# First weight slab in two column halves, with the value products of four tiles in a pass per half

### Which function is being tuned?

```python
h = rmsnorm(x, norm_g)                   # 2048 x 1024
p = h @ w_in                             # 1024 x 3584: a_val, a_glu, a_gate, q, k, v, b_gate
y_a = conv_branch(a_val, a_glu) * silu(a_gate)        # 512 wide
y_b = diff_attention(rope(q), rope(k), v) * silu(b_gate)   # 4 heads, 512 wide
out = rmsnorm(x + concat(y_a, y_b) @ w_out, final_norm_g)
```

### What does the change do?

The value slab is stored in HBM as two halves of 256 columns, each contiguous per partition, and loaded by two transfers with a semaphore each. TensorE makes the products of tiles 0 to 3 with the first half, then those with the second half; tiles 4 to 15 are done whole as before. ScalarE takes the row sums five tiles ahead, not three. The thresholds of the other slabs' semaphores move by one load of slot 0.

```diff
-    SLAB_VALUE = [16, 16, 16, 32, 32, 32, 48]
+    SLAB_VALUE = [0, 16, 16, 16, 32, 32, 32]
...
+        def v_half(t, h):
+            for dt in range(8):
+                ins = pe.matmul(PA[:, t, h * 256:(h + 1) * 256], lhsT=hT[:, dt, t * 128:(t + 1) * 128],
+                                rhs=wsl[:, 0, dt, h * 256:(h + 1) * 256], start=(dt == 0), stop=(dt == 7),
+                                skip_group_check=True)
+            if h == 1:
+                ins.then_inc(s_pj, 1)
+
         transpose_x(0)
-        for t in range(NT):
+        for t in range(4):
+            transpose_x(t + 1)
+            pe.wait_ge(s_hT, t + 1)
+            if t == 0:
+                pe.wait_ge(d_wv[0], 16)
+            v_half(t, 0)
+        pe.wait_ge(d_wv[1], 16)
+        for t in range(4):
+            v_half(t, 1)
+        for t in range(4, NT):
             if t + 1 < NT:
                 transpose_x(t + 1)
             pe.wait_ge(s_hT, t + 1)
-            if t == 0:
-                pe.wait_ge(d_w[0], SLAB_VALUE[0])
             tm_group(t, 0, t)
...
-        for t in range(3):
+        for t in range(5):
             row_sum(t)
         for t in range(NT):
-            if t + 3 < NT:
-                row_sum(t + 3)
+            if t + 5 < NT:
+                row_sum(t + 5)
...
-        load_slab(0)
+        for h in range(2):
+            pool.dma_start(out=wsl[:, 0, :, h * 256:(h + 1) * 256],
+                           in_=w_in[0, :, h * 2048:(h + 1) * 2048].rearrange("p (dt c) -> p dt c", dt=8)).then_inc(
+                               d_wv[h], 16)
...
-    return np.ascontiguousarray(
-        np.stack([w[:, list(c)].reshape(8, 128, 512).transpose(1, 0, 2).reshape(128, 4096) for c in cols]))
+    slabs = [w[:, list(c)].reshape(8, 128, 512).transpose(1, 0, 2) for c in cols]
+    slabs[0] = slabs[0].reshape(128, 8, 2, 256).transpose(0, 2, 1, 3)
+    return np.ascontiguousarray(np.stack([s.reshape(128, 4096) for s in slabs]))
```

More of the change, by code:

```diff
@@ L123, in build @@
     d_x = [sem("d_x%d" % i) for i in range(NT)]
+    d_wv = [sem("d_wv%d" % i) for i in range(2)]
     d_w = [sem("d_w%d" % i) for i in range(3)]
```

### Where does the old version spend its time?

The page is one execution under the profiler, slowest core; times in us unless marked ns, Lnnn a source line. Parts: engine busy times, 40 slices in busy tenths (PEclk is TensorE's granted clock), DMA queues, the critical chain, the costliest instruction groups (busy, mean ns, idle before and its releaser), DMA issues.

```text
span 610.0 us, 13390 instructions; the slowest of 8 cores (603.7 to 610.0 us)
## 1 busy us (share of the span) xinstructions
PE 565.0 (93%) x4850; PEld 305.8 (50%) x4880; DVE 244.7 (40%) x402; ACT 372.1 (61%) x497; POOL 178.9 (29%) x186
## 2 busy tenths in 40 slices
PE   0799999999999799989899999999999999989994
PEld 0354444444434244334466666666666666654331
DVE  1575212003667887494522222222222222226566
ACT  2564111333222122574499999999999999965333
POOL 2222000005997665330003333333222222220000
PEclk9999999999999799999799999999999999999998
DMA  8967944403000180002640000000000000007884
GB/s 161 294 205 134 222 69 94 81 23 70 1 1 2 21 118 1 1 2 78 155 81 2 2 3 2 3 3 1 3 2 3 2 2 3 2 8 238 255 283 182
DMA packets 14670, 42.84 MB, mean 70 GB/s; under 512 B 2832, under 2 KB 6928, under 8 KB 13328
## 3 DMA queue, kind: packets, MB, share of 16 engines
q1 hardware_dynamic: 11056, 30.40, 16.2%
q0 software_dynamic: 3264, 11.54, 11.9%
q10 hardware_dynamic: 288, 0.07, 0.0%
HBM read 43.04 MB, written 8.39 MB: 84 GB/s over the span
## 4 chain that ended last, share of the span: by engine, by line
PE 45%; ACT 35%; issue 7%; DMA 6%; DVE 5%; ACTq 1%; POOL 0%; SPq 0%; DVEq 0%; POOLq 0%
ACT Eb L419 33%; PE PA L192 22%; PE PA L199 7%; PE PB L245 6%; PE PA L344 4%; DMA out<-rbuf 4%; DMA xf<-x 3%; DVE rbuf L601 1%; PE PA L280 1%; PE PB L280 1%; PE PB L208 1%; DVE cT L545 1%; PE PB L169 1%; PE PB L309 1%; ACTq L418 1%
## 5 line engine op out<-in xcount | busy, mean ns | idle before, releaser
L419 ACT ACTIVATE Eb<-PA 128x1024 bf16<-128x1024 f32 x256 | 235.7, 1121 | 2.3 <-PE PA L293 2.1
L309 PE MATMUL PB<-Vg,Eb 128*128 128x129 bf16 x2048 | 162.1, 223 | 0.3 <-ACT Eb L419 0.3
L309 PEld LDWEIGHTS PB<-Vg,Eb 128*128 128x128 bf16 x2048 | 117.6, 98 | 55.0 <-issue 54.9
L192 PE MATMUL PA<-hT,wsl 128*128 128x512 bf16 x628 | 142.4, 379 | 0.7
L293 PE MATMUL PA<-QT,KT 64*128 64x256 bf16 x1024 | 101.7, 273 | 3.0 <-DVE hT L553 2.6
L192 PEld LDWEIGHTS PA<-hT,wsl 128*128 128x128 bf16 x640 | 62.2, 98 | 75.1 <-issue 0.6
L566 DVE RECIPROCAL small<-PB 128x4 f32<-128x4 f32 x32 | 5.8, 183 | 159.3 <-PE PB L309 151.2
L199 PE MATMUL PA<-wsl,hT 128*128 128x512 bf16 x249 | 59.5, 387 | 8.0 <-ACT Gt L409 3.1
L679 POOL TENSOR_TENSOR at_t<-at_o 128x512 f32<-128x512 f32 x16 | 16.6, 1040 | 153.1 <-DVE at_o L574 153.1
L344 PE MATMUL PA<-wout,hT 128*128 128x512 bf16 x250 | 56.1, 379 | 3.5 <-DVE rbuf L595 3.1
L293 PEld LDWEIGHTS PA<-QT,KT 64*128 64x128 bf16 x1024 | 36.5, 94 | 31.8 <-issue 5.1
(11 more groups left out here) (77 smaller groups left out, 513.1 us busy)
## 6 DMA issues: line engine op xcount, KB each, us to landing
xf<-x SPq DMA_DIRECT2D x32, 512.0 KB, 8.3
out<-rbuf SPq DMA_DIRECT2D x16, 512.0 KB, 5.1
wsl<-w_in POOLq DMA_DIRECT2D x7, 1024.0 KB, 10.5
u<-uT SPq DMA_DIRECT2D x32, 64.0 KB, 4.7
wpw<-w_pw POOLq DMA_DIRECT2D x4, 512.0 KB, 12.7
wout<-w_out POOLq DMA_DIRECT2D x1, 2048.0 KB, 16.3
cosT<-c_cos SPq DMA_DIRECT2D x1, 1024.0 KB, 16.1
sinT<-c_sin SPq DMA_DIRECT2D x1, 1024.0 KB, 24.2
```

The lines of the kernel that those rows point to most:

```text
L192: ins = pe.matmul(PA[:, g % 4, :], lhsT=wsl[:, slot, dt, col * 128:(col + 1) * 128], rhs=hT[:, dt, tc * 512:(tc + 1) * 512], start=(dt == ...
L309: ins = pe.matmul(PB[:, 2 * st + q2, j * 256:j * 256 + 129], lhsT=Eb[:, g % 3, j, kp * 256 + q2 * 128:kp * 256 + (q2 + 1) * 128], rhs=Vg[: ...
L419: act.activation(out=Eb[:, g % 3, :, :], in_=PA[:, 2 * (g % 2):2 * (g % 2) + 2, :], func=AF.Exp, scale=0.125).then_inc(s_e, 1)
```

### How long did it take before?

| | |
|---|---|
| time, median of 3 runs | 612.62 us (611.45 to 612.66) |
| the profiled execution: its own time | 611.87 us |
| its span, slowest core (all: 603.7 to 610.0) | 610.0 us |
| PE busy | 565.0 us (93%) |
| ACT busy | 372.1 us (61%) |
| DVE busy | 244.7 us (40%) |
| POOL busy | 178.9 us (29%) |

### What was expected?

The slab's arrival was taken to decide: second half at about 40 us, then 3.8 us and 12 tiles of 2.19 us, ending the pass near 70 instead of 57.5, 12 us more, about 625; predicted 624 us, range 608.5 to 628.

### What happened to the run time?

The edit cost 2.5% of the run time.

The changed kernel took 627.85 us in the median, against 612.08 us for the kernel before timed beside it: a ratio of 1.0253, 95% interval 1.0233 to 1.0273. Medians here are over all executions and ratios over fast ones, because in a slow one, as the changed kernel's fourth of 699.27 us, the cores of one die show a lower granted clock; its other three have a median of 627.59 us. It is slower by about 15.5 us (627.59 - 612.08). Its profiled execution took 628.1 us, with a span of 627.0 us on the slowest core (619.2 to 627.0 over all).

The account below looks back on a forecast made before the run.

Parts of the forecast that it names:

- Turns, packet for packet: DMA queues while slab and x load together: served alternately by packet, 32 slab against 34 x, now with 2048 slab packets.
- The second half's arrival: First value slab's load: first half lands at about 27 us, second, as x runs out, at about 40.
- price of a turn: DMA engines, slab beside x: 0.23 us per x packet plus 0.09 per small slab packet, 20 us per half.
- What remains after the second half: TensorE's value pass after 40 us: 3.8 us of second halves and 12 tiles of 2.19 us, ending near 70 us.
- The stages behind move along: Stages after the value pass: shift with its later end, 12 us more, to about 625 us.
- Row sums further ahead: Value pass, row sums taken earlier: can return at most about 1.5 us.
- The way to the other side: Slab load: bunched packets, halves by 15 and 22 us, steady TensorE work 3 to 4 us sooner, 609 us; faster 0.28.

### Why was the prediction right, and which term was too small?

The prediction was 624 us, in a range of 608.5 to 628, and named the mechanism that the runs confirm. The measured time lies close to the upper end.

**The main cause is that the first slab's packets became sixteen times as many and had to take turns with x.** Stored as 256 columns beside 256 others, a half is written in runs of 512 B, so the slab needs 2,048 packets instead of 128. While x loads, the DMA engines serve both queues packet for packet: 153 of the slab and 149 of x from 12 to 14 us in the changed kernel. The two halves were there at 28.46 and 44.01 us, where the whole slab was used at 18.57 us before. TensorE waited 12.77 us and 8.04 us for them, the value pass (the products of the sixteen tiles of x with this slab) ended at 74.44 us instead of 57.50, and what follows took 552.6 us against 552.5. Three runs show that this is the cause:
- with the halves in long runs, all else of the change kept, the ratio to the kernel before was 0.9987 (0.9959 to 1.0015) instead of 1.0253;
- with the short runs alone, in the kernel before, it was 1.0394 (1.0360 to 1.0429);
- with the short runs kept but x tiles 5 to 15 issued after the slab, TensorE made the second halves from 25.69 us and not 44.01, and the ratio was 1.0119 (1.0087 to 1.0151), for the next slab was late there, with a wait of 4.43 us.

**Turns, packet for packet (right).** The prediction read this from the kernel before, where 32 slab packets went beside 34 of x in 2 us, and carried it over to packets of 512 B. The Trainium skill, "DMA: Bandwidth & Descriptors", section "Queues, rings and completion order", says that an engine goes round the queues that have work and drains a whole packet, typically 9 to 17 descriptors, from one before it switches. The trace agrees on the turns, by 153 against 149; the counts do not show how many packets make one turn. The same page gives 512 B under "Specifications" as the least size for line rate. The trace agrees in the main for a queue that is alone: the 512 B packets moved 0.59 MB in 4 us with x held back, and packets of 8 KB for the next slabs moved 0.75 MB in 4 us (52 to 56 us of the kernel before). The size does not help a queue that shares its engines with larger packets.

**The second half's arrival (too early).** This is the term that was mis-sized. The prediction put the halves at about 27 and 40 us; TensorE had them at 28.5 and 44.0. Two errors stand in it. Its price of a turn, 0.23 us for x and 0.09 us for the slab, was too high: from 8 to 28 us they cost 0.786 x 20 us x 16 / 1353 = 0.19 and 0.260 x 20 us x 16 / 1272 = 0.07, together 0.25. By its own price, 20 us a half from a start at 7.5 us, the second half would have come at 47.5 us; it put 40, as x would run out, and gave no sum for that. What it left out is how far the ends of one load lie apart. TensorE waits until the load's semaphore has all sixteen increments, as many as there are DMA engines. In the trace the first half's came from 22.57 to 28.32 us, 25.1 in the mean, and the second half's from 36.54 to 43.87 us, 39.4 in the mean. With the measured price the prediction's sum gives 7.5 + 128 x 0.25 = 39.5 us for 128 slab packets on each engine, which is the mean, and the last increment came 4.5 us behind it. So the 40 was the time of the mean, and it was luck that a price too high and a step without a sum met there. The 4.0 us from 40 to 44.0 are most of the difference between 12 us forecast and 16.9 us measured at the end of the pass.

**What remains after the second half (right).** It was put at 3.8 us of second halves and 12 tiles of 2.19 us, 30.1 us in all; it took 74.44 - 44.01 = 30.4 us.

**The stages behind move along (right).** The 16.9 us at the end of the pass came out as 15.5 us in time.

**Row sums further ahead, worth at most 1.5 us (the pass gained more, the kernel lost).** In the kernel before with the row sums five tiles ahead and nothing else changed, tiles followed at 2.17 us instead of 2.29, and from the second tile's product on the pass took 32.2 us instead of 34.5, medians of the eight cores. But TensorE then waited 4.30 us for the next slab on the slowest core, and the kernel took 615.16 us, ratio 1.0056 (1.0025 to 1.0086). The bound looked at the pass and not at the load that gates what follows it: on the slowest core it was issued at 41.29 us, while small loads of constants were still coming in, and took 17.7 us to land; before it was issued at 46.70 us and took 10.0. That the constants are the reason was not tried.

**The way to the other side (fell).** A slab served in bunches, with the first half in by 15 us, would have meant 609 us. It was not served so. Even with each half in one long run per partition, where TensorE's first product, at 13.92 us, did not wait for the slab, the time was 612.92 us: x then came late, its fifth tile at 23.65 us and not at 21.05 as before, with row sums waiting 3.42 and 5.52 us for x, and the pass ended at 58.33 us. The DMA engines were busy with x at 96 to 102% from 20 to 36 us of that kernel, so what the slab gained, x had to lose.

### What carries over to other kernels?

When two queues share the DMA engines, count packets per transfer before and after a change of layout. Here the queues were served one packet each (153 against 149), so a queue's share of the bytes went by its bytes per packet, and a split along the inner dimension left the bytes alone and made 2,048 packets of 128. If a transfer is cut so that its first part comes early, keep each part in one run per partition, which took the loss away here and won nothing (612.92 us), and see what else in the same stage is fed by the same engines. When a landing is forecast, ask when the last of it is in and not the mean: here they lay 4.5 us apart. A faster pass is worth only what the next load allows: look at when that is issued, beside what, and when it lands, before the pass is shortened.

### What did the runs show that was not expected?

- The share that small packets lose is large and comes back at once: 96 slab packets in 2 us beside x, 1,163 in 4 us without it, six times the rate.
- A transfer is in well after the mean of its ends: the sixteen increments of the second half's semaphore came from 36.54 to 43.87 us, 39.4 in the mean.
- Taking row sums earlier, and nothing else, made the kernel slower by 0.56%, with a wait of 4.30 us for the next slab on the slowest core, 1.1 to 4.6 us on four others and none on three. That slab's load was issued 5.4 us earlier, while small loads of constants were still under way, and took 17.7 us instead of 10.0; that this is why was not tried.
